# A near-bias table copied inside SBUF, a cut last weight chunk and a norm row on another queue, in an eight-core decoder block

## The chip, the cores and the metric

The kernel runs on the 8 cores of one Trainium2 chip. Every core runs the same program on its own 64 of the 512 tokens. The metric is the device time of the slowest core in microseconds (us).

## What is computed

One layer of a decoder trunk in float32: three mixers side by side (block-sparse attention with a relative-position bias, a pooling mixer, a convolution), merged by gates, then a SwiGLU feed-forward (FFN) of width 2816. Cut to what matters here:

```python
h = rms_norm(x, pre_mix_g)
q, k, v, u_pool, u_conv, g_logits = split(h @ w_in)
logits = q @ k.T * scale + table[:, t5_bucket(q_pos - k_pos)]      # relative-position bias
attn = softmax(logits) @ v @ w_attn_o
merged = gates[0] * attn + gates[1] * pool + gates[2] * conv
x = x + rms_norm(merged @ w_out, post_mix_g)
gt, up = split(rms_norm(x, pre_ffn_g) @ w_ffn_in)
x = x + rms_norm((silu(gt) * up) @ w_ffn_out, post_ffn_g)
```

## The kernel before

Each core reads all weights, about 64 MB, once. Keys and values for all tokens come first (`w_k`, `w_v` and the tokens `x_keys`, in transfers of 256 KB and 1 MB). Everything behind that is a stream: the list `STREAM` names 61 chunks, nearly all of 1 MB, in the order in which TensorE uses them: `q`, `conv`, `pool`, three times four gate chunks, `branch`, `out`, three FFN units of four `gate` and four `up` chunks, ten chunks `down`, and two of 512 KB called `down_end`. SyncE (SP) issues them in that order into a ring of 15 slots in SBUF (line 275). Before a chunk goes into a slot used before, SP waits until TensorE has counted the old one as used (`chunk_used`, line 259).

TensorE takes a chunk when its slot's semaphore says that it has landed (`chunk`, line 689) and multiplies it in `halves` (line 683): the 1,024 columns of an output are two halves of 512 that lie in partitions 0 to 63 and 64 to 127 of one PSUM bank. A float32 matmul shows as two records in the profile, so a chunk of 1 MB is 8 records. The last product, `down` (line 940), ends with two chunks of one 128-row tile each.

Three places around the change:

- The near bias. The bias of a query against the nearest 192 keys depends on their distance alone. TensorE makes one row of 256 values per head (line 739), VectorE copies the eight rows to `near_sb` (line 525), SP stores them to the DRAM tensor `near_bias` (line 266) and later reads 64 shifted windows of each back into `bias` (line 272): partition i gets the row from element i on. SP puts the store ahead of the second chunk and the two reads ahead of the twelfth; ahead of the reads it waits for the sum of squares (`sq_added`), since `bias` lies over `sq`. ScalarE waits for the reads at line 411, VectorE adds the mask at line 565 and the scores follow.
- The norm rows. `gain_mix` and `gain_ffn` hold the weights of the two closing norms. GpSimd clears both and fetches them in eight small transfers (lines 346 to 349); VectorE spreads both over the partitions (line 617) between a gate sum and `convT`, which TensorE needs for the second branch chunk. `gain_ffn` is read only at the very end (lines 672 and 674).
- The tail. When the last chunk is used, ScalarE squares the output (line 493), TensorE sums pairs of partitions (`pair_sums`, line 962), GpSimd takes the power (line 360), VectorE scales and adds (line 678), and SP stores two halves.

Of the kernel before, what the change touches and what calls it, by code (L numbers as in the profile page):

```python
# [20 lines left out]
F32 = mybir.dt.float32  # L21
# [6 lines left out]
P = 128  # L28
# [3 lines left out]
OWN = SEQ // CORES  # L32
# [35 lines left out]
          [(f"ff{u}_{part}", 2, 2 * n) for u, (_, n) in enumerate(FF_UNITS) for part in ("gate", "up") for _ in range(4)] +  # L68
          [("down", 2, 1024)] * 10 + [("down_end", 1, 1024)] * 2)
FIRST, AFTER = {}, {}  # L70
# [13 lines left out]
def build(nc, x_keys, w_k, w_v, stream, pad_in, gate_rows_in, gain_rows_in, vecs, pool_share, rel_bias, onehot_in, w_pool_g, out):  # L84
    near_bias = nc.dram_tensor("near_bias", (2 * PAIRS, 256), F32, kind="Internal").ap()

    base = 16512

    def at(name, kb_offset, shape, dtype=F32, rows=P):
        return nc.alloc_sbuf_tensor_at(name, [rows] + shape, dtype, offset=base + int(kb_offset * 1024))  # L90
# [30 lines left out]
    onehot = at("onehot", A + 79.75, [256])  # L121
    near_sb = at("near_sb", A + 80.75, [256])

# [51 lines left out]
    with ExitStack() as ctx:  # L175
        bank = [ctx.enter_context(nc.psum_tensor(f"bank{i}", [P, 512], F32)) for i in range(8)]

        def sem(name):
            return ctx.enter_context(nc.semaphore(name))
# [8 lines left out]
            sem("x_turned"), sem("pool_w_full"))  # L188
        near_stored, near_loaded, out_stored = sem("near_stored"), sem("near_loaded"), sem("out_stored")

# [55 lines left out]
        @block.sync  # L246
        def _(sp):
            for k in range(KT):
                sp.dma_start(x_raw[:, k, :], x_keys[k]).then_inc(x_full[k], 16)
                sp.dma_start(kv_raw[:, k, :], w_k[k]).then_inc(wk_full[k], 16)  # L250
            for j in range(2):
                sp.dma_start(kv_raw[:, 8 + 4 * j:12 + 4 * j, :], w_v[j]).then_inc(wv_full[j], 16)
            seen = {}
            for c, (name, kk, width) in enumerate(STREAM):
                i = seen[name] = seen.get(name, -1) + 1
                slot = c % SLOTS
                if c >= SLOTS:

                    sp.wait_ge(chunk_used, c - SLOTS + 1)
                elif c >= SLOT_K:  # L260

                    sp.wait_ge(kv_step, 4 * (c - SLOT_K + 1))
                if c == 1:

                    sp.wait_ge(near_read, 1)
                    sp.dma_start(near_bias, near_sb[0:8, :]).then_inc(near_stored, 16)
                if c == SLOT_K:

                    sp.wait_ge(near_stored, 16)
                    sp.wait_ge(sq_added, KT)  # L270
                    for head in range(2):
                        sp.dma_start(bias[64 * head:64 * head + 64, :, 0:NEAR_KEYS],
                                     bass.AP(near_bias.tensor, head * 256, [[1, OWN], [512, PAIRS], [1, NEAR_KEYS]]))\
                            .then_inc(near_loaded, 16)
                sp.dma_start(ring[:, slot, 0:kk * width], stream[name][i]).then_inc(ring_full[slot], 16)

            for cols in CUT:
                sp.wait_ge(out_ready, cols.stop // CUT[0].stop)
                sp.dma_start(out[:, cols], x1[:, cols]).then_inc(out_stored, 16)
            sp.wait_ge(out_stored, 16 * len(CUT))  # L280

        @block.gpsimd
        def _(pool):
            steps = 0

            def link(ins):

                nonlocal steps
                steps += 1
                ins.then_inc(pool_step, 1)  # L290
                pool.wait_ge(pool_step, steps)
# [53 lines left out]
            pool.wait_ge(taps_summed, 2)  # L345
            for i, gain in enumerate((gain_mix, gain_ffn)):
                link(pool.memset(gain[:, :], 0.0))
                for r in range(4):
                    pool.dma_start(gain[32 * r:32 * r + 1, :], gain_rows_in[r:r + 1, i]).then_inc(gain_rows_full, 16)
            pool.wait_ge(ms_conv_made, 1)  # L350
# [12 lines left out]
        def _(act):  # L363
# [34 lines left out]
            act.activation(rstd_row[:, 0:SEQ], bank[0][:, :], ACT.Copy).then_inc(row_read, 1)  # L398

            act.wait_ge(kv_step, 2 * KT)  # L400
            act.wait_ge(rstd_made, 1)
# [8 lines left out]

            act.wait_ge(near_loaded, 32)
            act.wait_ge(pad_spread, 1)
# [77 lines left out]
            ffT_part(2)  # L490
            act.wait_ge(chunk_used, AFTER["down_end"])
            act.wait_ge(ssq_made, 2)
# [3 lines left out]
        def _(dve):  # L496
# [37 lines left out]
            dve.wait_ge(rstd_made, 1)  # L534

            dve.wait_ge(near_stored, 16)
            for t in range(4):
# [14 lines left out]
            def spread(t, full, n, made):  # L552

                dve.wait_ge(full, n)
                dve.stream_shuffle(t, t, [0] * 32).then_inc(made, 1)
# [59 lines left out]
            gate_sum("gate_attn", 0, 3)  # L615
            for i, gain in enumerate((gain_mix, gain_ffn)):
                spread(gain[:, :], gain_rows_full, 128, gain_spread)
            dve.wait_ge(y_tanh_made, 1)
# [21 lines left out]

            dve.wait_ge(gain_spread, 2)
            dve.wait_ge(ssq_made, 1)
# [18 lines left out]
            for u, (_, n) in enumerate(FF_UNITS):  # L661
# [4 lines left out]
                if u >= 2:  # L666
                    dve.wait_ge(ff_turned, u - 1)
                dve.scalar_tensor_tensor(ff[:, u % 2, 0:n], ff_silu[:, u % 2, 0:n], stat[:, rs_sq], bank[up][:, 0:n],  # L668
                                         ALU.mult, ALU.mult).then_inc(ff_made, 1)

            dve.wait_ge(ssq_made, 3)
            dve.tensor_tensor(y_gain[:, CUT[0]], bank[6][:, CUT[0]], gain_ffn[:, CUT[0]], ALU.mult).then_inc(y_gained, 1)  # L672
# [9 lines left out]
        def _(pe):  # L682
            def halves(dst, n, lhsT, w, start, stop):

                for h in range(2):
                    ins = pe.matmul(dst[64 * h:64 * h + 64, 0:n], lhsT, w[:, h * n:(h + 1) * n], start=start, stop=stop)  # L686
                return ins

            def chunk(c):

                _, kk, width = STREAM[c]
                pe.wait_ge(ring_full[c % SLOTS], 16 * slot_uses(c))
                return ring[:, c % SLOTS, 0:kk * width].rearrange("p (k w) -> p k w", k=kk)
# [243 lines left out]

            last = [(FF_UNITS[-1][1] // P - 1, h) for h in range(2)]

            def down(u):  # L940
                pe.wait_ge(ffT_made, u + 1)
                for j in range(FF_UNITS[u][1] // P):
                    c = FIRST["down"] + 4 * u + j
                    for h in range(2):
                        end = u == len(FF_UNITS) - 1 and (j, h) in last
                        if h == 0 or end:
                            w = chunk(c + h if end else c)
                        ins = halves(bank[6], HALF, ffT[:, u, j, h, :], w[:, 0 if end else h, :], (u, j, h) == (0, 0, 0),
                                     end and h == 1)
                        if h == 1 or end:  # L950
                            ins.then_inc(chunk_used, 1)
# [126 lines left out]
```

## Time and profile before

| | us |
|---|---|
| median of the runs of before (218.45 to 219.1) | 218.77 |
| the profiled execution's own time | 218.86 |
| its span on the slowest core | 217.1 |
| spans of the eight cores | 215.6 to 217.1 |
| TensorE busy in the span | 189.4 (87%) |
| VectorE, ScalarE, GpSimd busy | 61.8, 45.3, 39.2 |

The span is the time from the first to the last instruction of the slowest core; the time of an execution has what lies around it as well. The profile's page lists busy times by engine, the share in which the DMA engines were busy in 40 slices, and groups of instructions with what ended the idle time before them. The granted clock is TensorE's share of its full speed; the slowest core ran at full speed until some 110 us, and at about 0.81 of it for most of the rest. Engines are PE (TensorE), PEld (its weight loads), DVE (VectorE), ACT (ScalarE), POOL (GpSimd) and SP (SyncE); a q behind the name is the engine's own queue of instructions that issue transfers.

### The profile page before, as it was taken

Reading aid. Unit: us, or ns where it says so; the run is one execution under the profiler, and the core shown is the slowest. Engines: PE = TensorE matmul, PEld = TensorE weight load, DVE = VectorE, ACT = ScalarE, POOL = GpSimd, SP = SyncE. Lnnn points to the kernel's source line nnn. Section 1 sums busy time; section 2 is a strip of 40 time slices with the busy share of each in tenths; the row PEclk is TensorE's granted clock in tenths of the full one; section 3 lists DMA queues with packets and bytes.
Section 4 is the critical chain, followed back from the end, with each engine's and each line's share of the span. In section 5 each row is a group of like instructions: output and inputs, shape, how many; then the busy total and the mean of one; then the engine's idle time right before and its main releaser. Section 6 shows DMA issues by size and latency. Waiting matters only on the chain.

```text
span 217.1 us, 2233 instructions; the slowest of 8 cores (215.6 to 217.1 us)
## 1 busy us (share of the span) xinstructions
PE 189.4 (87%) x881; PEld 89.5 (41%) x881; DVE 61.8 (28%) x126; ACT 45.3 (21%) x89; POOL 39.2 (18%) x58
## 2 busy tenths in 40 slices
PE   6999999999999999999795999767797787688790
PEld 6688888677545353732232332211132222121220
DVE  0577943670007993207304010101010100000003
ACT  4778352200514513211102010001010101000001
POOL 7500793100501956300001010000000000000001
PEclk9999999999999999999997988888888888888887
DMA  6999999999999999999999999999999999999801
GB/s 148 274 298 363 344 340 344 344 302 325 272 325 383 325 343 335 330 325 356 344 350 338 314 337 337 341 350 334 344 330 345 337 351 341 337 325 370 291 26 48
DMA packets 13255, 68.19 MB, mean 314 GB/s; under 512 B 2131, under 2 KB 3132, under 8 KB 6460
## 3 DMA queue, kind: packets, MB, share of 16 engines
q1 hardware_dynamic: 12224, 67.78, 92.8%
q10 hardware_dynamic: 380, 0.14, 0.4%
q0 software_dynamic: 640, 0.12, 0.4%
q8 instruction: 7, 0.11, 0.2%
q14 instruction: 4, 0.03, 0.1%
HBM read 67.76 MB, written 0.27 MB: 313 GB/s over the span
## 4 chain that ended last, share of the span: by engine, by line
PE 51%; issue 40%; DVE 3%; DMA 2%; POOL 1%; ACT 1%; POOLq 0%; DVEq 0%
PE bank L686 21%; PE bank L784 5%; PE bank L726 4%; PE bank L732 3%; PE bank L729 3%; PE bank L716 3%; PE bank L718 3%; PE bank L717 3%; DMA vec<-in_vecs_dram 2%; PE bank L847 1%; PE bank L826 1%; PE bank L817 1%; PE bank L901 1%; PE bank L761 1%; POOL stat L322 0%
## 5 line engine op out<-in xcount | busy, mean ns | idle before, releaser
L686 PE MATMUL bank<-ring,xT 128*64 128x512 f32 (+1 forms) x192 | 50.1, 660 | 9.3 <-DMA ring<-in_ff_up_dram 4.9
L686 PEld LDWEIGHTS bank<-ring,xT 128*64 128x64 f32 x192 | 13.7, 153 | 43.4 <-issue 18.7
L686 PE MATMUL bank<-ring,ffT 128*64 128x512 f32 x88 | 25.4, 709 | 6.6 <-DMA ring<-in_down_dram 6.6
L686 PE MATMUL bank<-ring,h_own 128*64 128x512 f32 (+1 forms) x128 | 25.2, 542 | 0.0
L511 DVE TENSOR_TENSOR kv_lo<-kv_raw,kv_hi 128x512 fp32r<-128x512 f32 x16 | 14.3, 901 | 14.0 <-ACT kv_hi L377 13.7
L686 PEld LDWEIGHTS bank<-ring,ffT 128*64 128x64 f32 x88 | 6.3, 153 | 24.1 <-DMA ring<-in_down_dram 12.0
L360 POOL TENSOR_TENSOR stat<-stat 128x1 f32<-128x1 f32 x1 | 0.6, 567 | 85.0 <-DVE stat L638 85.0
L686 PEld LDWEIGHTS bank<-ring,h_own 128*64 128x64 f32 x128 | 9.1, 137 | 13.4 <-issue 12.3
L716 PE MATMUL bank<-kv_hi,x_hi 128*128 128x512 f32 x32 | 13.1, 409 | 0.0
L377 ACT ACTIVATE kv_hi<-kv_raw 128x512 fp32r<-128x512 f32 x16 | 10.0, 628 | 14.3 <-PE bank L718 6.8
L717 PE MATMUL bank<-kv_lo,x_hi 128*128 128x512 f32 x32 | 12.5, 390 | 0.0
L718 PE MATMUL bank<-kv_hi,x_lo 128*128 128x512 f32 x32 | 12.5, 390 | 0.0
L784 PE MATMUL bank<-ring,h_own 128*96 128x512 f32 (+1 forms) x32 | 10.7, 488 | 0.0
L672 DVE TENSOR_TENSOR y_gain<-bank,gain_ffn 128x256 f32<-128x256 f32 x1 | 0.4, 425 | 33.3 <-ACT junk L493 33.3
L726 PE MATMUL bank<-x_hi,kv_hi 128*128 128x512 f32 x32 | 8.8, 396 | 1.1 <-ACT kv_hi L377 1.1
L476 ACT ACTIVATE ff_tanh<-bank,stat 128x512 f32<-128x512 f32 (+1 forms) x3 | 2.0, 652 | 37.0 <-PE bank L686 26.9
L318 POOL TENSOR_TENSOR ss<-ss,sq 128x512 f32<-128x512 f32 x6 | 9.5, 1583 | 0.5
L668 DVE SCALAR_TENSOR_TENSOR ff<-ff_silu,stat,bank 128x512 f32<-128x512 f32 (+1 forms) x3 | 2.1, 702 | 25.2 <-PE bank L686 25.2
L482 ACT ACTIVATE ffT<-bank 128x512 f32<-128x512 f32 (+1 forms) x3 | 1.7, 562 | 33.7 <-PE bank L934 33.7
L729 PE MATMUL bank<-x_hi,kv_lo 128*128 128x512 f32 x32 | 8.6, 390 | 0.0
L732 PE MATMUL bank<-x_lo,kv_hi 128*128 128x512 f32 x32 | 8.6, 390 | 0.0
L664 DVE SCALAR_TENSOR_TENSOR ff_silu<-ff_tanh,bank 128x512 f32<-128x512 f32 (+1 forms) x3 | 1.9, 643 | 22.9 <-ACT ff_tanh L476 22.9
(167 smaller groups left out, 208.0 us busy)
## 6 DMA issues: line engine op xcount, KB each, us to landing
ring<-in_down_dram SPq DMA_DIRECT2D x10, 1024.0 KB, 30.1
ring<-in_ff_gate_dram SPq DMA_DIRECT2D x8, 1024.0 KB, 31.8
ring<-in_ff_up_dram SPq DMA_DIRECT2D x8, 1024.0 KB, 32.9
ring<-in_gate_pool_dram SPq DMA_DIRECT2D x4, 1024.0 KB, 31.8
ring<-in_gate_conv_dram SPq DMA_DIRECT2D x4, 1024.0 KB, 31.3
ring<-in_gate_attn_dram SPq DMA_DIRECT2D x4, 1024.0 KB, 24.5
ring<-in_branch_dram SPq DMA_DIRECT2D x4, 1024.0 KB, 24.7
ring<-in_out_dram SPq DMA_DIRECT2D x4, 1024.0 KB, 25.7
```

Of the source, the lines that this page charges most:

```text
L318: pool.tensor_tensor(ss[:, :], ss[:, :], sq[:, k, :], ALU.add).then_inc(sq_added, 1)
L377: act.activation(kv_hi[:, i % KV_STAGE, :], kv_raw[:, i, :], ACT.Copy).then_inc(w_hi_made, 1)
L511: dve.tensor_tensor(kv_lo[:, i, :], kv_raw[:, i, :], kv_hi[:, i % KV_STAGE, :].bitcast(F32), ALU.subtract)\
L686: ins = pe.matmul(dst[64 * h:64 * h + 64, 0:n], lhsT, w[:, h * n:(h + 1) * n], start=start, stop=stop)
L716: pe.matmul(dst, a_hi, b_hi, start=start, stop=False)
L717: pe.matmul(dst, a_hi, b_lo, start=False, stop=False)
L718: return pe.matmul(dst, a_lo, b_hi, start=False, stop=stop)
L726: pe.matmul(bank[p][:, :], w_hi[p], x_hi[:, k, :], start=k == 0, stop=False)
L729: pe.matmul(bank[p][:, :], kv_lo[:, k, p * P:(p + 1) * P], x_hi[:, k, :], start=False, stop=False)
L732: ins = pe.matmul(bank[p][:, :], w_hi[p], x_lo[:, k, 0:SEQ], start=False, stop=k == KT - 1)
L761: pe.matmul(bank[0][:, :], ones[:, :], diag[:, :, :].rearrange("p t c -> p (t c)"), start=True, stop=True)\
L784: ins = pe.matmul(dst[0:NEAR_TOK, 0:n], near[k], w[:, i, :], start=k == 0, stop=k == KT - 1)
```

## The change

Four edits. The DRAM tensor `near_bias` is gone: ScalarE's queue issues eight transfers, one for each head, that read the shifted windows straight from one partition of `near_sb`, which has moved to a free place. The fetch of `gain_ffn` goes from GpSimd to SP, in four transfers ahead of the last `down` chunk, and its spread goes to the end of VectorE's FFN work. The input `gain_rows` has each row twice, for these transfers. The last 512 KB of `w_ffn_out` come as two chunks of 256 KB, `down_cut`, each with the left or right 256 columns of both halves.

```diff
-          [("down", 2, 1024)] * 10 + [("down_end", 1, 1024)] * 2)
+          [("down", 2, 1024)] * 10 + [("down_end", 1, 1024), ("down_cut", 1, 512), ("down_cut", 1, 512)])
...
-    near_bias = nc.dram_tensor("near_bias", (2 * PAIRS, 256), F32, kind="Internal").ap()
...
-    near_sb = at("near_sb", A + 80.75, [256])
+    near_sb = at("near_sb", A + 71, [256])
...
-                if c == 1:
-
-                    sp.wait_ge(near_read, 1)
-                    sp.dma_start(near_bias, near_sb[0:8, :]).then_inc(near_stored, 16)
-                if c == SLOT_K:
-
-                    sp.wait_ge(near_stored, 16)
-                    sp.wait_ge(sq_added, KT)
-                    for head in range(2):
-                        sp.dma_start(bias[64 * head:64 * head + 64, :, 0:NEAR_KEYS],
-                                     bass.AP(near_bias.tensor, head * 256, [[1, OWN], [512, PAIRS], [1, NEAR_KEYS]]))\
-                            .then_inc(near_loaded, 16)
+                if c == FIRST["down_end"] - 1:
+
+                    sp.wait_ge(gain_ffn_zero, 1)
+                    sp.dma_start(gain_ffn[0:P:16, 0:384], gain_rows_in[:, 1, 0:384]).then_inc(gain_ffn_full, 16)
+                    sp.dma_start(gain_ffn[0:P:32, 384:480], gain_rows_in[0:8:2, 1, 384:480]).then_inc(gain_ffn_full, 16)
+                    for r in range(2):
+                        sp.dma_start(gain_ffn[32 * r:P:64, 480:HALF], gain_rows_in[2 * r:8:4, 1, 480:HALF]).then_inc(gain_ffn_full, 16)
...
-            for i, gain in enumerate((gain_mix, gain_ffn)):
-                link(pool.memset(gain[:, :], 0.0))
-                for r in range(4):
-                    pool.dma_start(gain[32 * r:32 * r + 1, :], gain_rows_in[r:r + 1, i]).then_inc(gain_rows_full, 16)
+            link(pool.memset(gain_mix[:, :], 0.0))
+            for r in range(4):
+                pool.dma_start(gain_mix[32 * r:32 * r + 1, :], gain_rows_in[2 * r:2 * r + 1, 0]).then_inc(gain_rows_full, 16)
+            pool.memset(gain_ffn[:, :], 0.0).then_inc(gain_ffn_zero, 1)
...
+            act.wait_ge(near_read, 1)
+            act.wait_ge(sq_added, KT)
+            for place in range(2 * PAIRS):
+                p, half = place // 2, place % 2
+                row = near_sb[place:place + 1, :]
+                act.dma_start(bias[64 * half:64 * half + 64, p, 0:NEAR_KEYS],
+                              bass.AP(row.tensor, row.offset, [list(row.ap[0]), [1, OWN], [1, NEAR_KEYS]])).then_inc(near_loaded, 16)
...
-            act.wait_ge(near_loaded, 32)
+            act.wait_ge(near_loaded, 128)
...
-            dve.wait_ge(near_stored, 16)
...
-            for i, gain in enumerate((gain_mix, gain_ffn)):
-                spread(gain[:, :], gain_rows_full, 128, gain_spread)
+            spread(gain_mix[:, :], gain_rows_full, 64, gain_spread)
...
+            spread(gain_ffn[:, :], gain_ffn_full, 64, gain_spread)
+            dve.wait_ge(gain_spread, 2)
             dve.wait_ge(ssq_made, 3)
...
+                    if end:
+                        for i, cols in enumerate(CUT):
+                            w = chunk(FIRST["down_cut"] + i)
+                            ins = halves(bank[6][:, cols], HALF // 2, ffT[:, u, j, 1, :], w[:, 0, :], False, i == 1)
                             ins.then_inc(chunk_used, 1)
```

SP's transfers from the last of `w_v` on, before and then now (the line, what is filled from what, partitions by elements, how many in a row):

```order
L252 DMA kv_raw<-in_w_v_dram 128x2048 x2
L275 DMA ring<-in_q_dram 128x2048
L266 DMA near_bias<-near_sb 8x256
L275 DMA ring<-in_q_dram 128x2048
L275 DMA ring<-in_conv_dram 128x2048 x2
L275 DMA ring<-in_pool_dram 128x2048
L275 DMA ring<-in_gate_pool_dram 128x2048 x4
L275 DMA ring<-in_gate_conv_dram 128x2048 x2
L272 DMA bias<-near_bias 64x4x192 x2
L275 DMA ring<-in_gate_conv_dram 128x2048 x2
```

In the changed kernel the same stretch reads:

```order
L250 DMA kv_raw<-in_w_v_dram 128x2048 x2
L268 DMA ring<-in_q_dram 128x2048 x2
L268 DMA ring<-in_conv_dram 128x2048 x2
L268 DMA ring<-in_pool_dram 128x2048
L268 DMA ring<-in_gate_pool_dram 128x2048 x4
L268 DMA ring<-in_gate_conv_dram 128x2048 x4
```

The store and the two reads of `near_bias` have left SP's queue. At that queue's end, in the changed kernel:

```order
L268 DMA ring<-in_down_dram 128x2048 x9
L264 DMA gain_ffn<-in_gain_rows_dram 8x384
L265 DMA gain_ffn<-in_gain_rows_dram 4x96
L267 DMA gain_ffn<-in_gain_rows_dram 2x32 x2
L268 DMA ring<-in_down_dram 128x2048
L268 DMA ring<-in_down_end_dram 128x1024
L268 DMA ring<-in_down_cut_dram 128x512 x2
```

Four small transfers have come ahead of the last `down` chunk, and the second `down_end` is two chunks. ScalarE, around the end of the values' weights, in the changed kernel (`rstd_row` is the tokens' scale, `v_tok` the values, `q_tok` the queries):

```order
L370 ACTIVATE kv_hi<-kv_raw 128x512 x4
L391 ACTIVATE rstd_row<-bank 128x512
L398 DMA bias<-near_sb 64x1x192 x8
L404 ACTIVATE v_tok<-bank,stat 128x512 x4
L406 ACTIVATE x_tok<-bank 128x512
L408 ACTIVATE q_tok<-bank 128x256
L410 ACTIVATE conv_tok<-bank 96x512
L415 ACTIVATE bias<-pad_mask,bias 128x320 x4
```

The eight transfers have come in between `rstd_row` and `v_tok`; the rest of ScalarE's order is as before.

## Rows read from the trace of the kernel before

**Rows 1.** The page's head: the span of the slowest core.
```profile
span 217.1 us, 2233 instructions; the slowest of 8 cores (215.6 to 217.1 us)
```

**Rows 2.** The page: mean busy share of the DMA engines, tenths, 40 slices.
```profile
DMA  6999999999999999999999999999999999999801
```

**Rows 3.** Waits: who waited for whom; us in total, times, longest.
```profile
PE bank L686 <- DMA ring<-in_down_dram: 6.6, 10, 1.2
PE bank L686 <- DMA ring<-in_ff_up_dram: 4.9, 8, 1.1
PE bank L686 <- DMA ring<-in_ff_gate_dram: 4.1, 6, 1.0
...
SPq L275 <- PE bank L686: 72.7, 36, 4.8
...
SPq L270 <- POOL ss L318: 5.1, 1, 5.1
```

**Rows 4.** DMA issues: count, KB each, us from issue to landing.
```profile
ring<-in_down_end_dram SPq DMA_DIRECT2D x1, 512.0 KB, 30.8
...
bias<-near_bias SPq DMA_DIRECT2D x1, 192.0 KB, 28.9
...
gain_ffn<-in_gain_rows_dram POOLq DMA_DIRECT2D x4, 2.0 KB, 6.2
...
178.88 2.69 SPq L275 DMA_DIRECT2D ring<-in_down_end_dram  x1
```

**Rows 5.** The tail in order of time: start, duration, what, idle before.
```profile
207.29 4.43 PE L686 MATMUL bank<-ring,ffT 128*64 128x512 f32 x16 [0.34 <-DMA ring<-in_down_dram]
...
212.49 0.42 DVE L672 TENSOR_TENSOR y_gain<-bank,gain_ffn 128x256 f32<-128x256 f32 x1 [33.28 <-ACT junk L493]
```

**Rows 6.** SP's issues in order of time, 21 to 47 us.
```profile
21.60 2.89 SPq L275 DMA_DIRECT2D ring<-in_gate_pool_dram  x1
...
34.53 2.93 SPq L272 DMA_DIRECT2D bias<-near_bias  x2
37.51 9.91 SPq L275 DMA_DIRECT2D ring<-in_gate_conv_dram  x2
```

**Rows 7.** Stretches: engines' busy us, then clock, DMA share and GB/s last.
```profile
5.00:15.00 10.00, 9.05 (x39) 6.88 (x39) 6.13 (x13) 7.45 (x14) 3.34 (x7) 1.00 0.98 274
45.00:58.00 13.00, 13.00 (x78) 9.39 (x73) 2.65 (x11) 3.29 (x6) 3.37 (x5) 1.00 1.01 308
58.00:64.00 6.00, 6.00 (x15) 2.26 (x14) 0.00 (x0) 0.00 (x0) 0.00 (x0) 1.00 0.96 266
64.00:65.00 1.00, 1.00 (x6) 0.70 (x5) 0.00 (x0) 0.60 (x2) 0.00 (x0) 1.00 1.03 426
64.00:68.00 4.00, 4.00 (x21) 2.93 (x20) 2.98 (x8) 2.40 (x5) 0.00 (x0) 1.00 1.03 410
100.00:110.00 10.00, 8.59 (x42) 2.80 (x40) 3.26 (x7) 0.77 (x2) 0.00 (x0) 1.00 0.99 341
```

**Rows 8.** ScalarE in order of time: its issues, then 41 to 65 us.
```profile
1.65 0.63 ACTq L366 DMA_DIRECT2D onehot<-in_onehot_dram  x1
2.31 0.35 ACTq L367 DMA_DIRECT2D share<-in_share_dram  x1
...
41.62 0.60 ACT L398 ACTIVATE rstd_row<-bank 128x512 f32<-128x512 f32 x1 [0.76 <-PE bank L761]
53.76 2.42 ACT L403 ACTIVATE v_tok<-bank,stat 128x512 f32<-128x512 f32 x4 [11.54 <-PE bank L718]
...
64.40 0.59 ACT L409 ACTIVATE conv_tok<-bank 96x512 f32<-96x512 f32 x1 [6.64 <-PE bank L784]
```

**Rows 9.** VectorE in order of time, at the spread of the norm rows.
```profile
98.79 0.73 DVE L555 STREAM_SHUFFLE gain_ffn<-gain_ffn 128x512 f32<-128x512 f32 x1
```

**Rows 10.** The chain that ended last: start, duration, what.
```profile
53.72 3.60 PE bank L686 x32
...
107.39 7.04 PE bank L686 x32
```

More of the change, by code:

```diff
@@ L188, in build @@
             sem("x_turned"), sem("pool_w_full"))
-        near_stored, near_loaded, out_stored = sem("near_stored"), sem("near_loaded"), sem("out_stored")
+        near_loaded, out_stored, gain_ffn_zero, gain_ffn_full = sem("near_loaded"), sem("out_stored"), sem("gain_ffn_zero"), sem("gain_ffn_full")
         chunk_used = sem("chunk_used")
@@ L490, in _ @@
             ffT_part(2)
-            act.wait_ge(chunk_used, AFTER["down_end"])
+            act.wait_ge(chunk_used, AFTER["down_cut"])
             act.wait_ge(ssq_made, 2)
@@ L638, in mean_square @@
                 dve.tensor_scalar(stat[:, col], src, 1.0 / D_MODEL, eps, ALU.mult, ALU.add).then_inc(ms_late_made, 1)
-            dve.wait_ge(gain_spread, 2)
+            dve.wait_ge(gain_spread, 1)
             dve.wait_ge(ssq_made, 1)
@@ L935, in turn_ff @@
                 ins.then_inc(ff_turned, 1)
-            last = [(FF_UNITS[-1][1] // P - 1, h) for h in range(2)]
             def down(u):
                 pe.wait_ge(ffT_made, u + 1)
-                for j in range(FF_UNITS[u][1] // P):
+                tiles = FF_UNITS[u][1] // P
+                for j in range(tiles):
                     c = FIRST["down"] + 4 * u + j
[L944 to L950, printed above, removed]
+                    w = chunk(c)
+                    end = u == len(FF_UNITS) - 1 and j == tiles - 1
+                    for h in range(1 if end else 2):
+                        ins = halves(bank[6], HALF, ffT[:, u, j, h, :], w[:, h, :], (u, j, h) == (0, 0, 0), False)
+                    ins.then_inc(chunk_used, 1)
+                    if end:
+                        for i, cols in enumerate(CUT):
+                            w = chunk(FIRST["down_cut"] + i)
+                            ins = halves(bank[6][:, cols], HALF // 2, ffT[:, u, j, 1, :], w[:, 0, :], False, i == 1)
                             ins.then_inc(chunk_used, 1)
@@ L1044 @@
     feeds["down"] = chunks(a["w_ffn_out"][0], down_order[:-2], 2)
-    feeds["down_end"] = chunks(a["w_ffn_out"][0], down_order[-2:], 1)
+    feeds["down_end"] = chunks(a["w_ffn_out"][0], down_order[-2:-1], 1)
+    end = a["w_ffn_out"][0][down_order[-1] * P:(down_order[-1] + 1) * P].reshape(P, 2, 2, HALF // 2)
+    feeds["down_cut"] = end.transpose(2, 0, 1, 3).reshape(2, P, HALF)
     feeds = {k: np.ascontiguousarray(v) for k, v in feeds.items()}
@@ L1054 @@
     feeds["gate_rows"] = quadrants(a["b_gate"][0])
-    feeds["gain_rows"] = quadrants(np.concatenate([a["post_mix_g"][0], a["post_ffn_g"][0]]))
+    feeds["gain_rows"] = np.repeat(quadrants(np.concatenate([a["post_mix_g"][0], a["post_ffn_g"][0]])), 2, axis=0)
     in_maps = []
```

## The prediction

> **What bounds the kernel now.** I read the page's head first: spans of 215.6 to 217.1 us; the rest is read from the slowest core [rows 1]. Then the page's line of DMA busy shares: nine tenths or more in every slice from the second to the thirty-seventh [rows 2]. So I asked next who waits for whom. TensorE ends ten waits on `down`, eight on `up` and six on `gate` weights, 6.6 + 4.9 + 4.1 = 15.6 us, and all of these stand in the FFN [rows 3]. The queue's own waits tell the rest: SP waits 72.7 us for TensorE to free slots [rows 3], but even a chunk of 512 KB lands 30.8 us after its issue [rows 4], which at 341 GB/s is 10.5 MB queued ahead of it, so the DMA engines never run dry. The end of the kernel is therefore the end of the stream plus a tail. In the tail the last full `down` chunk has landed at 207.29 us; TensorE then does 16 matmul records in 4.43 us without a stop, to 211.7, and ScalarE, VectorE, GpSimd and the store end the span at 217.1 [rows 5]. What an edit is worth is read from two places: how many microseconds of DMA time it takes out of the stream, at whatever place, and what it does behind 207.3 us. TensorE time saved in the middle only makes TensorE wait longer for the FFN's weights.
>
> The profiled execution took 218.86 us, 1.76 more than its span, and lies 0.09 over the median of 218.77. I sum against 218.86 and take the 0.09 off at the end.
>
> **The bias rows leave HBM.** Now two transfers of 192 KB read the shifted windows out of `near_bias`; they are issued from 34.53 us on, land 28.9 us after the second issue, about 64, and the stream's dent is where they pass [rows 4, 6]. Between 58 and 64 us the core's DMA engines move 266 GB/s against 341 in an ordinary stage (100 to 110 us), between 64 and 68 it catches up with 410 [rows 7]. A GB/s is a KB per us, so: 6 x 266 = 1,596 KB in place of 2,046, a shortfall of 450 KB; the bias rows themselves are 393 KB (2 x 192 KB) that are no weights, so the weights lose 843 KB; the catch-up gives 4 x (410 - 341) = 276 KB back. Net 567 KB, at 341 GB/s **1.66 us**. The bounds are 393/341 = 1.15 us (only the bytes count) and 843/341 = 2.47 us (the catch-up would have come anyway). I take 1.66, the whole stretch. The 8 KB store into `near_bias` goes too, 0.02 us, counted as nothing.
>
> **The copies that replace them.** Eight transfers on ScalarE's queue move the same 512 rows of 768 bytes, now from SBUF to SBUF. HBM serves none of it, but the same 16 DMA engines must carry it, and no row before shows an SBUF-to-SBUF copy. Lower bound of the cost: nothing, if they fill time in which the engines stand and wait for HBM. That there is such time is read from the best microsecond: the engines moved 426 GB/s at 64 us and 341 in the mean, so a fifth of their time is waiting [rows 7]. Upper bound by the same row: 393 KB at 426 GB/s is 0.92 us of all engines, paid in full. I take 0.4 us, in the middle, a little towards the hidden end, since the fifth is there all the time. What a slow source could do is a rival below, with its far bound.
>
> **Issuing them.** ScalarE's issues at the start last 0.35 to 0.63 us [rows 8]. Eight of them are 2.8 to 5.0 us, placed behind `rstd_row`, which ends at 42.2; ScalarE then stands idle for 11.54 us until `v_tok` at 53.76 [rows 8]. Both waits ahead of the copies are over long before: SP's reads of the bias, which need both, start at 34.53 [rows 6]. So it costs nothing. If that cover were gone, say each issue stretched like SP's 2.89 us on a full queue at 21.60 [rows 6], the eight would take 23 us, `v_tok`, `x_tok` and `q_tok` would come about 12 us late, and TensorE, which takes `q_tok` up behind the conv chunks at 64.4 us [rows 8], would stop for some 5 us. That too is inside the 15.6 us for which TensorE later waits on the stream. Behind the copies the wait for `near_loaded` stands behind `conv_tok`, at 65 us [rows 8], over 10 us after copies that land as quickly as small transfers do here (6.2 us [rows 4]).
>
> **SP's side.** SP no longer waits 5.1 us for the sum of squares ahead of the twelfth chunk [rows 3], nor for `near_read`. Chunks are issued earlier into a queue that is some 30 us deep: 0. VectorE's lost wait for `near_stored` is worth TensorE time in the first third at most: 0 too.
>
> **The last norm row.** Four GpSimd transfers of 2 KB become four on SP, 16 rows in all, ahead of the last `down` chunk. An issue lasts 0.35 to 0.63 us, as on ScalarE [rows 8], some 2 us in all, put in front of issues that land some 30 us later [rows 4]: 0. Its spread over partitions (0.73 us [rows 9]) leaves the stretch ahead of `convT`, which TensorE takes for the second branch chunk; that shortens TensorE's way to the FFN by 0.7 us at most and is lost in its waits for weights: 0. It now stands behind the last FFN product on VectorE and waits for rows that land with the stream, at about 207; with 0.73 us it is done near 208, and the multiply that needs it starts at 212.49 [rows 5]: 4.5 us of cover. Only `y_gain` and what follows is queued behind it.
>
> **The cut of the last 512 KB.** The second `down_end` lands at 178.88 + 30.8 = 209.7 [rows 4]; TensorE, going without a stop from 207.29, reaches it after 12 of 16 records, at 210.6 [rows 5]. So the last landing has 0.9 us of cover and cutting it in halves gains nothing: the columns that TensorE must do behind 207.3 are the same. Four narrow matmuls instead of two wide ones: 32 records of 256 columns take 3.60 us, 32 of 512 columns 7.04 [rows 10], so 2% of the last quarter, 0.03 us. Rows of 2 KB, as the first transfers have them, move at 274 GB/s (5 to 15 us) and wide ones at 341 [rows 7]; for 524 KB that is 1.91 against 1.54 us, 0.4 us later, inside the cover. The sum takes 0.
>
> **Sum.** 218.86 - 1.66 + 0.4 = 217.6; less the 0.09, **217.5 us**, 0.6% under before.
>
> **Rivals.**
> *Same engine time, no gain.* The stream is paced by the engines and their small rows, not by HBM; the 512 rows cost as much from SBUF as from HBM. For it: the DMA share stays at 0.96 in the dent [rows 7], so the engines were taken, not idle. Against it: their rate there fell to 266 where they can do 426. Price: 0 to -0.7 us, 218.1 to 218.8. The Trainium skill, "DMA: Bandwidth & Descriptors", section "Issuing engines are not separate DMA queues", says that transfers issued from ScalarE and SP end on the same 16 engines and interleave; by that rule ScalarE's queue is worth nothing in itself, and the sum would be 218.8.
> *One partition as the source: slower.* Each copy reads a single partition with all 16 engines. If a partition gives no more than one engine moves at its best, 426/16 = 26.6 GB/s, a copy of 49 KB takes 1.85 us, eight 14.8 us; a 768-byte row waits up to 16 x 768 / 26.6 GB/s = 0.46 us. An engine that alternates with the stream's 8 KB (0.384 us at 341/16 = 21.3 GB/s) is then paced by the 0.46, and loses 32 x 0.078 = 2.5 us over its 32 rows; if nothing overlaps, up to 14.8. Against the 1.66 gained that is 0.8 us slower, 219.6; it decides as soon as the copies cost the stream over 1.66 us, and passes 2% at 6. For it: nothing before reads one partition 64 times over; against: a pace of 0.46 beside 0.384 is close to hidden. The Trainium skill, "SBUF — State Buffer", section "Door 1: The DMA port swizzle", puts partitions 0 to 3 behind one DMA port and 4 to 7 behind another; no run shows that yet, and from its ceiling of 436 GB/s over 16 ports an estimate is 7.2 us for each four copies, which is the same time.
> *The whole dent goes.* From 45 to 58 us the stream also runs under 341, at 308 [rows 7]: 13 x 33 = 429 KB, 1.26 us. If SP's long issue behind the bias rows (9.91 us for two chunks [rows 6]) has its part in that, and the catch-up is no debt, the gain is 2.47 + 1.26 = 3.7 us, 215.1. Against it: the dip begins 13 us before the rows pass.
>
> **How the numbers follow.** The forecast with its own range, 216.5 to 218.0, gets 0.48; no gain 0.27; the slower one 0.17, of which 0.04 beyond 2%; the larger gain 0.08. The range of 216.1 to 219.4 takes in the forecast, no gain and the near half of the slower rival, and leaves out about 0.2. Two per cent, 4.4 us, is about what a measurement of this kernel tells from no change: faster than 214.4 gets 0.02, slower than 223.1 gets 0.04, within 0.94.
>
> **What would show it.** Right: no dent to 266 GB/s around 60 us; a last full `down` chunk taken up at about 206 us; the tail of some 10 us behind it unchanged, TensorE without a stop in it; eight ScalarE issues done by 48 us. No gain: a dent of about 1.7 us moved to 43 to 55 us. Slower: copies that land over a stretch of 15 us, with the stream well under 341 in it. The cut would be worth something only if TensorE stops for the last chunk. It is all wrong if the stream does not reach the end earlier by what the dent held.

## The result and the profile after

The changed kernel took 217.19 us in the median (216.61 to 218.3), the kernel before 218.63 on the same chip: a ratio of 0.9937, 95% interval 0.9916 to 0.9957. That is 1.38 us less (0.9 to 1.8), within 2%. Two more comparisons on other chips, further down, gave 0.9923 and 0.9945.

The changed kernel's page: its head, the line of DMA busy shares, and the queues of SP (q1) and ScalarE (q10) with packets, MB and share of 16 engines' span:

```profile
span 215.6 us, 2248 instructions; the slowest of 8 cores (213.9 to 215.6 us)
...
DMA  5999999999999999999999999999999999999811
...
q1 hardware_dynamic: 11840, 67.39, 92.4%
q10 hardware_dynamic: 1020, 0.54, 0.9%
```

It is bound as before [rows 1, 2]: the DMA engines are busy from end to end, now with 0.39 MB of copies on ScalarE's queue. The stretches of the slowest core (columns as in [rows 7]):

```profile
5.00:15.00 10.00, 9.55 (x41) 7.12 (x40) 5.64 (x12) 6.63 (x12) 3.34 (x7) 1.00 0.99 269
45.00:58.00 13.00, 13.00 (x76) 9.32 (x73) 2.65 (x11) 3.29 (x6) 3.37 (x5) 1.00 1.01 351
58.00:64.00 6.00, 6.00 (x15) 2.26 (x14) 0.56 (x2) 0.00 (x0) 0.00 (x0) 1.00 0.99 333
64.00:68.00 4.00, 4.00 (x22) 3.01 (x21) 2.70 (x7) 2.40 (x6) 0.00 (x0) 1.00 0.99 346
100.00:110.00 10.00, 8.60 (x42) 2.86 (x40) 2.98 (x6) 0.77 (x2) 0.00 (x0) 1.00 0.98 334
```

The dent is gone: 333 GB/s where 266 stood, and no catch-up of 410 behind it [rows 7]. The 351 GB/s from 45 to 58 us against 308 are hardly a faster stream: a copy's bytes are counted too, and the copies pass just then. Their eight landings, from the view of the tile `bias` (issues: shortest, median and longest in ns, first and last start; then us from issue to landing):

```profile
L398 ACTq DMA_DIRECT2D bias<-near_sb x8: 517/618/1162, 41.9 to 47.0; - x8
...
DMA to landing us min/median/max: 7.4/11.6/15.2
```

The first lands at 41.9 + 7.4 = 49.3 us, the last at 47.0 + 15.2 = 62.2, so one every 12.9 / 7 = 1.84 us, or 49 KB at 26.7 GB/s. Taken off, 26.7 from 351 leaves 324 GB/s for weights. In the mean of the eight cores it is some 339 - 26.7 = 312 after, and 314 before.

The places that the prediction spoke of, in order of time on the same core (ScalarE, SP's issues of the norm row, then VectorE and TensorE at the end):

```profile
41.52 0.60 ACT L391 ACTIVATE rstd_row<-bank 128x512 f32<-128x512 f32 x1 [0.78 <-PE bank L761]
41.91 5.78 ACTq L398 DMA_DIRECT2D bias<-near_sb  x8
53.68 2.42 ACT L404 ACTIVATE v_tok<-bank,stat 128x512 f32<-128x512 f32 x4 [11.56 <-PE bank L718]
...
64.33 0.59 ACT L410 ACTIVATE conv_tok<-bank 96x512 f32<-96x512 f32 x1 [6.64 <-PE bank L784]
64.82 1.45 ACT L415 ACTIVATE bias<-pad_mask,bias 128x320 f32<-128x320 f32 x3
...
174.16 0.73 SPq L264 DMA_DIRECT2D gain_ffn<-in_gain_rows_dram  x1
174.93 1.18 SPq L265 DMA_DIRECT2D gain_ffn<-in_gain_rows_dram  x1
176.16 1.03 SPq L267 DMA_DIRECT2D gain_ffn<-in_gain_rows_dram  x2
...
201.89 0.72 DVE L554 STREAM_SHUFFLE gain_ffn<-gain_ffn 128x512 f32<-128x512 f32 x1
206.72 3.66 PE L686 MATMUL bank<-ring,ffT 128*64 128x512 f32 x20 [0.43 <-DMA ring<-in_down_dram]
211.22 0.42 DVE L672 TENSOR_TENSOR y_gain<-bank,gain_ffn 128x256 f32<-128x256 f32 x1 [8.60 <-ACT junk L494]
```

ScalarE's gap of 11.56 us holds the eight issues. The norm row is spread by 202.6 us, 8.6 us before `y_gain` needs it. In the tail TensorE does its last 20 records (12 wide, 8 of half the width) without a stop. The waits:

```profile
PE bank L686 <- DMA ring<-in_down_dram: 10.9, 10, 1.8
PE bank L686 <- DMA ring<-in_ff_up_dram: 9.9, 10, 1.8
PE bank L686 <- DMA ring<-in_ff_gate_dram: 7.0, 6, 1.8
...
SPq L268 <- PE bank L686: 76.7, 37, 8.3
```

They grew to 27.8 us from 15.6 [rows 3] because this execution's slowest core ran near full speed, the earlier one's at 0.81 in the FFN: TensorE is done sooner and waits longer for the same stream. Such pairs of slowest cores mislead. Cores of the changed kernel (span, mean granted clock):

```profile
core 0: 213.9 us, clock 1.000
...
core 3: 215.1 us, clock 0.872
...
core 5: 215.6 us, clock 0.997
```

Before, cores 6 and 7 ran at 0.986 and above and took 216.0 us, the others 215.6 to 217.1. Between cores of like clock the gain is 1 to 2 us. Core 5 alone falls back to 215.6: a transfer adds 16 marks to its semaphore as its parts land, and half of the 16 of its last full `down` chunk are in at 201.4 us, among the earliest, while the last comes at 206.7, 5.3 us later (3.0 to 4.4 on the others), and TensorE waits for all 16.

So two more measures serve below, worked out from the landings in the trace, as means of the eight cores. One is the eighth of the 16 marks of the last full `down` chunk: 202.93 us before, 201.66 after, 1.27 earlier (its sixteenth: 206.84 and 205.36, 1.48 earlier). The other is **the stretch** from the eighth of 16 marks of the `pool` chunk (39 us) to that of the fourth `gate_attn` chunk (78 us). All bias rows or copies pass within it. It was 40.09 us before and 38.46 after: 1.63 us less. Each is read from a single trace: the changed kernel and e10, which are the same up to there, have 38.47 and 38.61 on one chip, so 0.15 us can be scatter. Chips differ, so kernels are set against each other within a chip where they can be.

### The profile page after: what moved, and what is told of

It reads as the page before. It is cut to its first block, busy times and chain, and to the rows that moved or that the text cites. A ratio compares the mean times of both kernels' runs of the same rounds, so it can differ in the third digit from the quotient of the medians.

```text
span 215.6 us, 2248 instructions; the slowest of 8 cores (213.9 to 215.6 us)
## 1 busy us (share of the span) xinstructions
PE 177.1 (82%) x885; PEld 87.9 (41%) x885; DVE 62.0 (29%) x126; ACT 45.1 (21%) x89; POOL 37.2 (17%) x54
## 4 chain that ended last, share of the span: by engine, by line
PE 51%; issue 40%; DVE 3%; ACT 2%; POOL 1%; ACTq 1%; POOLq 0%; DVEq 0%
PE bank L686 21%; PE bank L784 5%; PE bank L726 4%; PE bank L732 3%; PE bank L729 3%; PE bank L716 3%; PE bank L718 3%; PE bank L717 3%; PE bank L847 1%; PE bank L826 1%; PE bank L817 1%; ACT L374 1%; PE bank L761 1%; POOL stat L315 0%; PE bank L769 0%
## 5 line engine op out<-in xcount | busy, mean ns | idle before, releaser
L686 PE MATMUL bank<-ring,xT 128*64 128x512 f32 (+1 forms) x192 | 42.2, 567 | 17.2 <-DMA ring<-in_ff_up_dram 9.9
L686 PEld LDWEIGHTS bank<-ring,xT 128*64 128x64 f32 x192 | 12.4, 136 | 44.9 <-DMA ring<-in_ff_up_dram 18.3
L686 PE MATMUL bank<-ring,ffT 128*64 128x512 f32 (+1 forms) x92 | 21.1, 584 | 10.9 <-DMA ring<-in_down_dram 10.9
L686 PEld LDWEIGHTS bank<-ring,ffT 128*64 128x64 f32 x92 | 6.0, 136 | 25.1 <-DMA ring<-in_down_dram 14.1
L477 ACT ACTIVATE ff_tanh<-bank,stat 128x512 f32<-128x512 f32 (+1 forms) x3 | 2.0, 652 | 36.5 <-PE bank L686 27.8
L686 PE MATMUL bank<-ring,mixT 128*64 128x512 f32 x32 | 7.1, 595 | 0.0
```

## The experiments

Two theories at first. The forecast's: rows out of HBM cost the stream time that copies inside SBUF do not. The rival's: rows cost by their number wherever they come from, so that only the issuing queue or the other edits matter. Four kernels ran on one chip (before: 222.2 us there).

**One part alone.** e1 is the kernel before with the near edit and nothing else; e2 is the changed kernel with the near edit undone.

```diff
 e1, against before
-                        sp.dma_start(bias[64 * head:64 * head + 64, :, 0:NEAR_KEYS],
-                                     bass.AP(near_bias.tensor, head * 256, [[1, OWN], [512, PAIRS], [1, NEAR_KEYS]]))\
...
+                act.dma_start(bias[64 * half:64 * half + 64, p, 0:NEAR_KEYS],
+                              bass.AP(row.tensor, row.offset, [list(row.ap[0]), [1, OWN], [1, NEAR_KEYS]])).then_inc(near_loaded, 16)
```

e2 has the same two pieces the other way round, against the changed kernel.

> The near edit alone on the kernel before. Theory (the bias rows leave HBM, all else is 0): the whole gain of the change, ratio 0.993 to 0.995 of the kernel before, 217.2 to 217.5 us; last wait on a down chunk as in the changed kernel. Rival (the norm row or the cut tail carry a part): the ratio stays nearer to 1, 0.996 to 1.000.

> The changed kernel with the near edit undone: the norm row on SP and the cut tail alone. Theory: no gain, ratio 0.999 to 1.001. Rival (tail or norm row carry a part): 0.996 to 0.998. The dent to some 266 GB/s between 58 and 64 us is back by every theory.

e1: 0.9952 (0.9932 to 0.9972), stretch 38.76 us. e2: 0.9985 (0.9958 to 1.0012), stretch 40.92. With the rows in HBM the dent is back, here on e2's slowest core:

```profile
58.00:64.00 6.00, 6.00 (x15) 2.28 (x14) 0.00 (x0) 0.25 (x1) 0.00 (x0) 1.00 0.93 243
64.00:68.00 4.00, 4.00 (x20) 2.71 (x19) 1.77 (x6) 1.90 (x4) 0.00 (x0) 1.00 1.03 375
```

The times alone do not decide: e1's interval and e2's hold both the theory's ratio and the rival's. The stretch does, 2.16 us apart, all of it where the rows pass. The near edit carries the gain that can be seen; the other three cannot be told from nothing.

**No copies at all, and the rows by ScalarE's queue.** In e3 ScalarE fills the place from `rstd_row`; e4 fetches the rows from DRAM again, but on ScalarE's queue at the copies' place.

```diff
 e3, against the changed kernel
-                act.dma_start(bias[64 * half:64 * half + 64, p, 0:NEAR_KEYS], ...
+                act.activation(bias[:, p, 0:NEAR_KEYS], rstd_row[:, 0:NEAR_KEYS], ACT.Copy).then_inc(near_loaded, 1)
 e4, against the changed kernel
+                act.dma_start(bias[64 * head:64 * head + 64, :, 0:NEAR_KEYS],
+                              bass.AP(near_bias.tensor, head * 256, [[1, OWN], [512, PAIRS], [1, NEAR_KEYS]])).then_inc(near_loaded, 16)
```

> The changed kernel without the eight copies: the near bias is left out, ScalarE fills its place with another row that it has at hand. What the copies cost in the end. Forecast: 0.4 us less than the changed kernel, bounds 0 and 0.92; so 216.8 us, ratio to before 0.991 to 0.9935. Rival (the rows cost the stream as much from SBUF as from HBM): 1.3 to 1.7 us less, ratio about 0.986. If the copies lie wholly in time that the engines wait for HBM: as the changed kernel, 0.9937.

> The changed kernel, but the bias rows come from the DRAM tensor as before, in two transfers, issued by ScalarE at the place of the copies. Tells the source from the queue. Theory (what counts is that HBM serves 393 KB less): at least the bytes' 1.15 us come back, ratio 0.998 to 1.000. Rival (what counts is that the small rows pass beside the stream and not in its queue): as the changed kernel, 0.9937.

e3: 0.9901 (0.9868 to 0.9933; its eight runs spread from 218.92 to 221.8 us), stretch 38.53. e4: 1.001 (0.9988 to 1.0032), stretch 40.90. So in the stretch the rows from DRAM cost 40.90 - 38.53 = 2.4 us by either queue, and the copies 38.76 - 38.53 = 0.23, little more than the scatter.

Behind the stretch the copies' price grows: at the eighth mark of the last full `down` chunk e3 (202.67 us) is 1.04 us ahead of e1 (203.71), 2.8 ahead of e2 and 3.1 ahead of e4, and by the times e1's 0.9952 is 1.1 us above e3's 0.9901. Where the copies lose the other 0.8 us was not found.

SP's wait for the sum of squares, gone in e4 as in the changed kernel, is not what the stretch cost before. The queue is worth nothing for the time, as the Trainium skill ("DMA: Bandwidth & Descriptors", section "Issuing engines are not separate DMA queues") says: 40.90 against e2's 40.92. But the rule did not lead to the rival it was cited for: what matters is where the bytes are read. (The rows land sooner by ScalarE's queue, 13.9 and 20.0 us after issue in e4, 26.8 and 30.3 in e2; the stream pays the same.)

**Twice the copies.** If a copy is paced by its one partition, sixteen take twice as long and ScalarE, which waits for them, comes late. That also tests the claim that a late ScalarE is covered by later waits. It ran on another chip (before: 222.05 us), with the changed kernel again, e6 and e7.

```diff
+                act.dma_start(bias[64 * half:64 * half + 64, p, NEAR_KEYS:2 * NEAR_KEYS],
+                              bass.AP(row.tensor, row.offset, [list(row.ap[0]), [1, OWN], [1, NEAR_KEYS]])).then_inc(near_loaded, 16)
...
-            act.wait_ge(near_loaded, 128)
+            act.wait_ge(near_loaded, 256)
```

> The changed kernel with each of the eight copies issued twice; the second lands in columns that ScalarE fills anew afterwards. The price of one set of copies, from the other side. Forecast (0.4 us a set): 0.002 over the changed kernel of this call. Wholly hidden: the same as it. As in the run without copies (0.9901 against 0.9937): 0.0036 over it. Rival (the rows cost as much from SBUF as from HBM, about 1.7 us): 0.008 over it. In the trace, 16 copies of 1.85 us would land over some 28 us if one partition sets their pace, and ScalarE, whose wait for them stands at 65 us, would be held to about 75 us; that is inside what TensorE later waits for weights.

> The changed kernel once more, unchanged, beside the three that are built on it. Every theory: the ratio of the first measurement, 0.9916 to 0.9957.

The changed kernel again: 0.9923 (0.9896 to 0.995), stretch 38.82. e5: 1.0001 (0.9967 to 1.0034), stretch 39.25. Of e5, in this order: the landings, ScalarE in order of time, two rows of the waits, two stretches.

```profile
DMA to landing us min/median/max: 8.1/16.6/25.1
```

```profile
78.17 1.92 ACT L417 ACTIVATE bias<-pad_mask,bias 128x320 f32<-128x320 f32 x4 [12.89 <-DMA bias<-near_sb]
```

```profile
PE bank L807 <- ACT pool_tok L421: 11.8, 1, 11.8
...
SPq L268 <- PE bank L688: 102.4, 43, 18.7
```

```profile
80.00:85.00 5.00, 4.59 (x20) 1.38 (x22) 3.16 (x8) 2.11 (x7) 3.27 (x1) 0.50 0.99 342
85.00:90.00 5.00, 5.00 (x22) 1.57 (x20) 4.89 (x11) 1.83 (x6) 4.69 (x6) 0.86 0.63 220
```

First landing 42.3 + 8.1 = 50.4 us, last 53.1 + 25.1 = 78.2, again 1.85 us apiece. The second eight cost the stretch only 0.43 us, yet the whole is 0.0078 over the changed kernel, the rival's number. The trace shows another cause than the rival's.

ScalarE stood for 12.9 us, `pool_tok` was late, TensorE stopped for 11.8 us, SP got no free slots for up to 18.7 us, and from 85 to 90 us the DMA engines ran dry, at 0.63 of their time: 5 x 0.37 = 1.9 us, which is about what the whole kernel lost (0.0078 x 222 = 1.7); between the fourth `gate_attn` and the last `down` chunk e5 takes 126.7 us, the changed kernel 125.0. Ten of the 11.8 us were hidden; what ended the hiding was the depth of the queue, not TensorE's later waits. One thing cannot be told apart from the stop itself: TensorE took up its work again at a granted clock of 0.50, and 0.86 from 85 us on (1.00 in the changed kernel), so it also freed slots more slowly.

**Wide rows at the start** (`x_keys` and most of `w_k` in pairs, rows of 4 KB): could the 269 GB/s of the first stretch be had back?

```diff
-                sp.dma_start(kv_raw[:, k, :], w_k[k]).then_inc(wk_full[k], 16)
+                sp.dma_start(kv_raw[:, k:k + 2, :], w_k[k // 2]).then_inc(wk_full[k], 16)
```

> The changed kernel with the first 4 MB of the stream (x_keys and w_k) in rows of 4 KB in place of 2 KB: transfers 2 to 7 of each are fetched in pairs. A version that could beat both. Theory (the stretch from 5 to 15 us runs at 270 GB/s because its rows are of 2 KB): it rises to about 340, and the end comes 1.5 to 2.0 us earlier, ratio 0.985 to 0.987 of the kernel before. Rival (the start is slow for another reason, such as the small transfers of the other queues): as the changed kernel, 0.9937.

0.9915 (0.9884 to 0.9946), not to be told from 0.9923. Its slowest core:

```profile
5.00:10.00 5.00, 2.03 (x5) 1.68 (x6) 1.56 (x3) 1.15 (x2) 3.33 (x7) 0.79 0.81 221
10.00:15.00 5.00, 5.00 (x20) 3.42 (x19) 1.98 (x4) 3.57 (x7) 0.00 (x0) 0.87 0.99 332
```

From 10 us on this core moves 332 GB/s, but from 5 to 10 only 221, and it is not typical. In the mean of the eight cores e6 moves 170, 274 and 308 GB/s from 2, 5 and 10 us on, the changed kernel 223, 250 and 288. So the rate does rise with the wide rows, but not to 340, and what it gains from 5 us on it lost ahead of that; TensorE, which did 4.1 us of work from 5 to 10 us, did 2.6. The eighth mark of the `pool` chunk is at 39.8 us in both. The stretch behind it is 38.12 against 38.82, and no edit of e6 explains that: it is the largest difference between two kernels that are the same there.

**Why do rows out of HBM cost 2.4 us?** Their 393 KB are 1.15 us at 341 GB/s. Either it matters that all 512 rows lie in one place of 8 KB, or rows of 768 bytes are dear out of HBM, or the price has nothing to do with rows. e7 takes rows of 768 bytes, 2 KB apart, out of `w_v`; e8 and e9 take rows of 6 KB.

```diff
 e7
+                act.dma_start(bias[64 * half:64 * half + 64, :, 0:NEAR_KEYS], w_v[half, 0:64, :, 0:NEAR_KEYS]).then_inc(near_loaded, 16)
 e8
+                act.dma_start(bias[64 * half:64 * half + 64, 0:3, :], w_v[half, 0:64, 0:3, :]).then_inc(near_loaded, 16)
 e9
+                act.dma_start(bias[64 * half:64 * half + 32, 0:3, :], w_v[half, 0:32, 0:3, :]).then_inc(near_loaded, 16)
```

> The changed kernel, but in place of the copies ScalarE fetches as many rows of 768 bytes from DRAM, out of the values' weights, where each row has its own place 2 KB from the next (the near bias is left out, its place holds other numbers). Tells why the rows from DRAM cost about 2 us where their bytes are worth 1.15. If it is the 8 KB place that all engines read at once: the bytes alone remain, some 1.15 us over the run without copies, ratio 0.995 to 0.996. If it is the smallness of the rows: as with the rows out of the small tensor, 0.999 to 1.001.

> As the run with the rows out of the values' weights, but the same 393 KB come in 128 rows of 3 KB times two transfers' worth of width (6 KB a row, 64 rows each) instead of 512 rows of 768 bytes; the near bias is left out. Tells whether rows from DRAM cost about 2.3 us of stream for their smallness or for their bytes. Smallness: the bytes' 1.15 us remain, so the stretch from the pool chunk's to the fourth gate_attn chunk's landing is about 1.15 us longer than without copies, ratio to before 0.994 to 0.996. Bytes beside the stream cost that much in any form: 2.3 us, ratio 0.999 to 1.001.

> The near bias is left out of the computation here. At the place of the copies ScalarE's queue fetches exactly the bytes of the old bias rows, 393 KB, as 64 rows of 6 KB out of w_v (two transfers of 32 rows); ScalarE writes something else into the rest of the place. If the old reads cost their stretch because of their 512 small rows, wide rows should cost only their bytes, 393 KB / 341 GB/s = 1.15 us: the stretch from the landing of the pool chunk to that of the fourth gate_attn chunk about 39.6 us (38.5 without, 40.7 to 40.9 with small rows), and a ratio of 0.996 to before. If it is the bytes and their place in the queue, whatever their rows, the stretch stays at 40.7 to 40.9 us and the ratio at 1.00 to 1.002.

e7: 1.0019 (0.9999 to 1.0039), stretch 40.75 on the chip where the changed kernel has 38.82, so the shared place is not the main cause. Four of e7's cores ran at a granted clock of 0.81 through these windows; on the four at full clock it has 40.60, the changed kernel 38.97 on the same four.

e8 moved 128 rows, 786 KB, twice what its expectation says: 1.0047 (1.0023 to 1.007), stretch 41.05 on a chip of its own. That is 2.6 us over the 38.5 of the changed kernel on two other chips of like speed, for bytes worth 2.30; without a mark on its own chip it settles nothing.

e9 has the right size: 0.9964 (0.9947 to 0.998), stretch 39.48 on the chip of the next pair, where the changed kernel has 38.47. With the copies' 0.23, over no transfer at all, that is 39.48 - 38.47 + 0.23 = 1.24 us, near the 1.15 of the bytes; e7's is 40.75 - 38.82 + 0.23 = 2.2, or 1.9 on its four cores at full clock. Beside the 0.7 us of e6 that nothing explains, that gap of 0.7 to 1.0 us would be weak by itself, but the times agree, with intervals apart: e7 is 0.0096 over the changed kernel of its chip, e9 0.0019 over that of its own. e9's rows are past before 58 us (its slowest core, then the landings of e9 and of e4):

```profile
58.00:64.00 6.00, 6.00 (x16) 2.27 (x15) 0.26 (x2) 0.00 (x0) 0.00 (x0) 1.00 1.01 340
64.00:68.00 4.00, 4.00 (x21) 2.84 (x20) 3.01 (x7) 2.40 (x5) 0.00 (x0) 1.00 1.00 346
```

```profile
DMA to landing us min/median/max: 7.0/7.9/8.8
```

```profile
DMA to landing us min/median/max: 13.9/16.9/20.0
```

So in the stretch half to two thirds of the rows' price is bytes and the rest comes with the narrow rows out of HBM; rows of the same width out of SBUF pay little of either there. What in the memory or the engines makes them dear was not tried. Nor was it tried what lies between e7's 1.9 to 2.2 and e4's 2.4: e7's rows also start 2 KB apart, e4's one element (4 bytes) apart.

**The cut**, undone alone, on the chip of e9 (before: 219.33 us), with the changed kernel as its mark:

```diff
-          [("down", 2, 1024)] * 10 + [("down_end", 1, 1024), ("down_cut", 1, 512), ("down_cut", 1, 512)])
+          [("down", 2, 1024)] * 10 + [("down_end", 1, 1024)] * 2)
```

> The changed kernel with the last 512 KB in one chunk as before. If the cut is worth nothing, as predicted, the ratio is that of the changed kernel on the same chip within 0.001 (0.992 to 0.9945) and TensorE's last run of records has the same length behind the last full down chunk. If the cut helps, this run is 0.4 to 0.9 us later than the changed kernel (0.995 to 0.998), with a stop of TensorE ahead of its last records.

> The changed kernel itself, as the mark for the other two runs: 0.9923 to 0.9937 by its two earlier comparisons; the pool chunk to the fourth gate_attn chunk in 38.5 to 38.8 us.

Without the cut 0.995 (0.9923 to 0.9977), with it 0.9945 (0.9923 to 0.9967). TensorE's last records on a core at full speed (core 6), without the cut:

```profile
206.31 3.65 PE L686 MATMUL bank<-ring,ffT 128*64 128x512 f32 x16 [0.43 <-DMA ring<-in_down_dram]
```

3.65 us for 16, against 3.66 for 20 with the cut, and on no core of e10 does a stop break these 16 (3.78 us at most at full speed): the cut is worth nothing that can be seen (the intervals leave room for some 0.6 us either way).

## Why the prediction was right, and where it was not

- **The bias rows leaving HBM**, 1.66 us: right in kind, too small. On the chip of the result it was 1.63 + 0.23 = 1.9 us, on that of e1 to e4 2.4, near the upper bound of 2.47. The step that failed is "Net 567 KB", the rate that the stream would have had without the rows. With e3's own windows as the mark (means of the eight cores: 327, 316 and 345 GB/s from 45, 58 and 64 us on, against e2's 320, 248 and 387) the same sum is 13 x 7 + 6 x 68 + 393 - 4 x 42 = 724 KB, 2.1 us: the rows cost something ahead of the dent too, and the catch-up was smaller than against 341. The lower bound, that only bytes count, is near the price of wide rows (e9).
- **The copies**, 0.4 us, a choice between two bounds: 0.23 in the stretch (e1 to e3), 0.43 for eight more (e5), so there the low end is right. But at the last full `down` chunk it is 1.04, and by the times 1.1 on the same chip (e1 to e3); against the changed kernel on other chips (0.9923 to 0.9945) it is 0.5 to 1.0, with intervals that overlap. At the end the price is nearer to the upper bound, 0.92, or over it.
- **The sum**: net 1.26 us foreseen; 1.63 to 2.2 (e1 against e2) in the stretch, 1.3 to 1.8 at the last full `down` chunk, 1.2 to 1.7 in the ratios. That it came out so near is in part luck: both terms were too small, and the two errors work against each other. What is lost behind the stretch was not found: from the fourth `gate_attn` to the last `down` chunk the kernel before takes 123.5 us, the changed one 124.0, e3 124.3 and e1 125.1.
- **Issuing them**: 5.78 us in a gap of 11.56, a little over the 5.0 foreseen, and free.
- **"Over 10 us after copies that land as quickly as small transfers do here (6.2 us)"** failed. They land one by one until 62.2 us, and ScalarE reads `bias` at 64.82: the cover is 2.6 us there and 1.1 on core 3, and one or two copies more would have used it up.
- **"That too is inside the 15.6 us"** named the wrong cover: e5's stop of 11.8 us cost 1.7, because the queue ran dry.
- **The rival of one partition as the source** had the pace (1.85 us a copy), and its consequence was wrong: the engines, though slowed on copies, lost 0.2 us of stream in the stretch and some 1.0 by its end, not 2.5. The port figures of the Trainium skill ("SBUF — State Buffer", section "Door 1: The DMA port swizzle") gave 7.2 us for four copies as an estimate; measured 7.4. **No gain** fell with e4. **The whole dent** fell as well: the higher rate from 45 to 58 us is the copies' own bytes (312 against 314 GB/s without them).
- **The norm row**, 0: issues of 2.9 us rather than 2, in a queue that is some 28 us ahead, and 8.6 us of cover in place of 4.5, since the four land ahead of a chunk and not with the last. **The cut**, 0: e10. Its price for rows of 2 KB, 274 GB/s, was read from the start of the kernel, where e6 shows that the width is at most a part of it. **The tail**: taken up at 206.72 where about 206 was foreseen, and 215.6 - 206.72 = 8.9 us at full speed against 9.8 at the lower clock [rows 1, 5], the same work.

## What to carry to other kernels

Where a stream from HBM bounds a kernel, price every other transfer by where it is read and how wide its rows are: where they passed, the same 393 KB cost 0.2 us out of SBUF, 1.2 in rows of 6 KB out of HBM and 1.9 to 2.4 in rows of 768 bytes. Follow the price to the end as well: there the copies had come to some 1.0 us, for a reason not found, and the narrow rows to 2.8 to 3.1. A copy out of one partition is slow by itself (1.85 us for 49 KB) yet takes less from the stream than narrow rows out of HBM, so look first for who waits for its landing and only then for what it takes away.

## What was not expected of the hardware

The time that packets take in a queue does not tell their price. On ScalarE's queue (q10; the first 380 packets are the start's) e3, e4 and e9 have, each on its slowest core:

```profile
q10 hardware_dynamic: 380, 0.14, 0.3%
```

```profile
q10 hardware_dynamic: 924, 0.54, 1.1%
```

```profile
q10 hardware_dynamic: 476, 0.54, 0.9%
```

With the changed kernel's 0.9%, three transfers that cost the stretch 2.4, 1.2 and 0.2 us show nearly the same share. The Trainium skill ("DMA: Bandwidth & Descriptors", section "Why small descriptors are slow (HBM only)") says that transfers inside SBUF escape the penalty of small pieces, and in the stretch e1 to e4 agree, 0.23 us against 2.4. It explains the penalty by some three cycles a packet and 32 bytes of metadata an operation; by these 768 bytes, 24 beats of 32, would cost an estimated 3/24 + 1/24, some 17% more. Here narrow rows cost 1.5 to 1.9 times the wide ones, 1.9 to 2.4 us against 1.24, and the measurement decides.
